# W2's staging tile, loaded and scaled in two halves

### What does this kernel compute?

```python
def sq_relu_mlp(h, w1, w2):
    return jnp.square(jax.nn.relu(h @ w1)) @ w2

x = x + mod[:, :, 5] * sq_relu_mlp(modulate(x, norm2_g[l], mod, 3), mlp_w1[l], mlp_w2[l])
```

### Which lines change?

The stage of W2 is loaded by two transfers of 512 KB. For sets 0 and 1 they follow each other; for sets 2 to 14 the first is issued right after the store of the fourth W2 piece of the set before, the second where the whole load stood; for set 15 both stand where the whole load stood. The two halves signal different semaphores (set 1 excepted: one semaphore, whose full count both halves wait for), and GpSimd waits for each half before it scales that half.

```diff
--- before.py
+++ after.py
@@ -576,7 +576,7 @@
 
         REUSED = {"w1_keep0": ("ada_in0", 16), "w1_keep1": ("ada_in1", 16), "w1_keep2": ("ada_in2", 16), "w1_keep3": ("ada_in3", 16),
                 "w1_keep4": ("F_in0", 128), "w1_keep5": ("F_in1", 128), "w1_keep6": ("F_in2", 128),
-                "w1_st": ("Gh0", 48), "w1_st2": ("Gh1", 48), "w2_st": ("Gh2", 32), "w2_st1": ("rgw_in", 64),
+                "w1_st": ("Gh0", 48), "w1_st2": ("Gh1", 48), "w2_st": ("Gh2", 32), "w2_st1": ("rgw_in", 64), "w2_sth": ("stage_in2", 32),
                 "x_park": ("park_st0", 32), "x_re": ("park_st1", 32), "f_hi": ("wo_hi", 16), "f_lo": ("wo_lo", 16), "w2_m": ("wo_m", 16),
                 "a_sum": ("f_s2", 16), "x_sub": ("f_tr", 16), "comb": ("f_x1t", 16), "comb_d": ("f_x1", FFT2)}
 
@@ -600,13 +600,13 @@
 
             return view(38, [BLK]) if x == 1 else conv_consts[:].rearrange("p a b -> p (a b)")
 
-        def w2_stage_sem(x):
-
-            return "w2_st1" if x == 1 else "w2_st"
+        def w2_stage_sem(x, f):
+
+            return "w2_st1" if x == 1 else "w2_sth" if f else "w2_st"
 
         def w2_stage_count(x):
 
-            return 16 if x < 2 else 16 * x
+            return 32 if x == 1 else 16 if x == 0 else 16 * x
 
         VSEQ = (0, 1, 3, 4, 5, 2, 6)
 
@@ -946,8 +946,8 @@
                     sp.dma_start(dst, w1v[:, 4 * kh:4 * kh + 4, 256 * x + P * fh:256 * x + P * fh + P]
                                  ).then_inc(S("stage_in0") if x == 0 else late_sem(w1_stage_sem(x)), 16)
 
-            def load_w2(x):
-                sp.dma_start(w2_stage(x), w2v[:, 2 * x:2 * x + 2]).then_inc(late_sem(w2_stage_sem(x)), 16)
+            def load_w2(x, f):
+                sp.dma_start(w2_stage(x)[:, f], w2v[:, 2 * x + f]).then_inc(late_sem(w2_stage_sem(x, f)), 16)
 
             def keep_w1(x, op):
                 sp.wait_ge(S("g_lo"), w_count(x, op))
@@ -998,8 +998,9 @@
             sp.wait_ge(S("h_sq"), N5 + NT)
             sp.dma_start(m5bc, dr["mod25"][1:2, :].rearrange("o (a b) -> o a b", a=2).broadcast_to([P, 2, BLK])).then_inc(S("row_in"), 16)
             sp.wait_ge(S("s_lo"), 7 * (NT // 2))
-            load_w2(0)
-            load_w2(1)
+            for x in range(2):
+                for f in range(2):
+                    load_w2(x, f)
             for s in range(NSET):
                 last = s == NSET - 1
                 v = list(w2_order(s - 1)) if s else []
@@ -1009,8 +1010,10 @@
                     keep_w1(s + 1, op)
                 for q in v[3:4]:
                     keep_w2(s - 1, q)
+                if s >= 2:
+                    load_w2(s, 0)
                 if s >= 2 and last:
-                    load_w2(s)
+                    load_w2(s, 1)
                 for op in WSEQ[2:4] if not last else ():
                     keep_w1(s + 1, op)
                 for q in v[4:5]:
@@ -1740,8 +1743,8 @@
 
             def w2_scale(x):
                 st = w2_stage(x)
-                pool.wait_ge(*late(w2_stage_sem(x), w2_stage_count(x)))
                 for f in range(2):
+                    pool.wait_ge(*late(w2_stage_sem(x, f), w2_stage_count(x)))
                     pool.tensor_tensor(st[:, f], st[:, f], m5bc, ALU.mult).then_inc(late_sem("w2_m"), 1)
 
             def w2_t1(x):
```

### Where does the old version spend its time?

The page is one execution under the profiler, slowest core; times in us unless marked ns, Lnnn a source line. Parts: engine busy times, 40 slices in busy tenths (PEclk is TensorE's granted clock), DMA queues, the critical chain, the costliest instruction groups (busy, mean ns, idle before and its releaser), DMA issues.

```text
span 2619.0 us, 39469 instructions
## 1 busy us (share of the span) xinstructions
PE 2457.4 (94%) x14636; PEld 1353.0 (52%) x14636; DVE 1743.4 (67%) x3086; ACT 1050.1 (40%) x2078; POOL 601.8 (23%) x511
## 2 busy tenths in 40 slices
PE   7888989998899999989997899999999999999997
PEld 2445646554667868676453344444444444444443
DVE  6861545578768656556577888888896655556575
ACT  3844444366543423333454445444423322222212
POOL 0408545100000000022235443444341000000020
PEclk9999999999999999999998899999999999999999
DMA  7404323000100000130354444444527533333322
GB/s 236 132 15 140 101 85 93 18 25 9 28 19 19 17 18 18 34 106 25 79 179 141 161 165 169 141 154 156 177 80 283 200 105 98 108 101 102 99 74 65
DMA packets 176455, 260.26 MB, mean 99 GB/s; under 512 B 21320, under 2 KB 90952, under 8 KB 175608
## 3 DMA queue, kind: packets, MB, share of 16 engines
q1 hardware_dynamic: 171656, 240.95, 29.2%
q0 software_dynamic: 4608, 16.78, 2.0%
HBM read 179.18 MB, written 78.50 MB: 98 GB/s over the span
## 4 chain that ended last, share of the span: by engine, by line
PE 62%; issue 15%; DVE 11%; ACT 7%; POOL 3%; DMA 2%; SPq 0%; ACTq 0%; DVEq 0%; POOLq 0%
PE pb L2951 17%; PE pb L3050 14%; PE pb L329 12%; PE pb L2936 3%; PE pb L3065 3%; PE pb L2886 2%; DVE arena L2377 2%; DVE arena L2461 1%; PE pb L2563 1%; POOL MS L1716 1%; PE pb L338 1%; PE pb L295 1%; DVE arena L2279 1%; PE pb L2768 1%; DVE arena L2286 1%
## 5 line engine op out<-in xcount | busy, mean ns | idle before, releaser
L2951 PE MATMUL pb<-arena 128*128 128x512 f16 (+2 forms) x2760 | 594.0, 377 | 27.0 <-DVE arena L2425 16.2
L3050 PE MATMUL pb<-arena 128*128 128x512 f16 x2352 | 513.7, 379 | 4.5 <-DVE arena L2461 3.7
L2951 PEld LDWEIGHTS pb<-arena 128*128 128x128 f16 x2760 | 268.5, 99 | 347.9 <-DVE arena L2279 25.6
L329 PE MATMUL pb<-arena 128*128 128x512 f16 (+1 forms) x1944 | 413.0, 374 | 13.3 <-DVE arena L1920 4.5
L3050 PEld LDWEIGHTS pb<-arena 128*128 128x128 f16 x2352 | 229.0, 98 | 284.9 <-DVE arena L2461 12.3
L2461 DVE SCALAR_TENSOR_TENSOR arena<-pb,arena 128x512 f32<-128x512 f32 x432 | 293.0, 685 | 47.1 <-PE pb L3050 24.3
L329 PEld LDWEIGHTS pb<-arena 128*128 128x128 f16 x1944 | 191.5, 99 | 232.8 <-issue 20.2
L1545 ACT ACTIVATE pb<-pb 128x512 f32<-128x512 f32 x192 | 111.7, 582 | 202.0 <-DVE pb L2432 98.6
L338 PE MATMUL pb<-arena 128*128 128x128 f16 x2880 | 173.1, 221 | 6.8 <-ACT arena L1316 4.9
L338 PEld LDWEIGHTS pb<-arena 128*128 128x128 f16 x2880 | 168.2, 99 | 9.5 <-ACT arena L1316 5.1
L1780 POOL TENSOR_TENSOR arena<-arena 128x512 f32<-128x512 f32 x8 | 13.4, 1701 | 498.9 <-DVE arena L2461 498.9
(11 more groups left out here) (359 smaller groups left out, 3874.6 us busy)
## 6 DMA issues: line engine op xcount, KB each, us to landing
w1x<-arena SPq DMA_DIRECT2D x112, 256.0 KB, 2.1
arena<-w1x SPq DMA_DIRECT2D x112, 256.0 KB, 2.7
w2x<-arena SPq DMA_DIRECT2D x106, 256.0 KB, 2.1
arena<-w2x SPq DMA_DIRECT2D x106, 256.0 KB, 2.9
arena<-in_x SPq DMA_DIRECT2D x128, 128.0 KB, 3.9
arena<-in_ada_rest POOLq DMA_DIRECT2D x32, 512.0 KB, 3.9
arena<-in_mlp_w SPq DMA_DIRECT2D x64, 256.0 KB, 6.2
arena<-in_mlp_w SPq DMA_DIRECT2D x16, 1024.0 KB, 5.6
```

What stands on the lines that cost most here:

```text
L329: mm = pe.matmul(pb[:, bank(jb, b), 0:n], whl[:, (i + 1) % 2, KT * ws + k, :], hT[:, k, hs, t0:t0 + n], start=(k == 0 and m == 0), stop=(k ...
L2951: mm = pe.matmul(pb[:, up_bank(pas, s, j), c], (lo if ws else hi)[:, k, :], token_op(b, L // 2, c)[:, k, hs, :], start=(k == 0 and m == 0) ...
L3050: mm = pe.matmul(pb[:, 4 + at % 4, :], left[:, hs, P * tt:P * tt + P], right[:, ws, :], start=(e == 0 and m == 0), stop=(e == 1 and m == 2))
```

### How long did it take before?

| what | us |
|---|---|
| median of 3 runs (2623.98 to 2626.32) | 2626.21 |
| profiled execution, its own time | 2620.8 |
| its span | 2619.0 |
| TensorE matmul busy over the span | 2457.4 |
| TensorE matmul busy, 1400 to 1499 (MLP's first sets, clock 0.86) | 75.34 of 99.00 |
| the same, 1499 to 1974 (later sets of the first pass, clock 1.00) | 470.51 of 475.00 |
| VectorE busy, 1499 to 1974 | 408.14 of 475.00 |
| TensorE waits for VectorE's evictions, 1500 to 1990 | 3.7 + 0.5 |
| GpSimd idle before the W2 scale, until W2's transfer, 15 times | 192.6 |
| a 1024 KB transfer of MLP weights, issue to landing (median) | 5.6 |

### Faster or slower?

New time over old: 1.0051, so slower.

The changed kernel takes 2639.07 us (median of 5 runs, 2635.45 to 2645.05) against 2626.32 us for the kernel before (5 runs beside it, 2623.98 to 2628.39). The ratio is 1.0051, 95% interval 1.0037 to 1.0065: 12.75 us slower.

A forecast was written before the change was run, and what follows sets the result against it. TensorE was taken as the bound, its matmuls filling 470.51 of 475.00 us, with VectorE following closely. Later sets lose 0.8 x 13 = 10 us, the first set wins 2.3: 2633 us predicted, range 2620 to 2643.

The forecast's parts named there:

- Main cause: Sets 2 to 14, up product: GpSimd's early scale makes one VectorE split wait up to 2 us, and the first eviction with it.
- The landing of the half: Sets 2 to 14: the half transfer takes 3.5 to 4 us from issue at 1511.4; its scale starts near 1515.2, not 1527.4.
- The prediction's way to a faster kernel: Half lands 1 to 2 us later, scale falls into VectorE's wait for ScalarE: 2620 us; faster by over 0.2%: 0.20.
- The delay of VectorE: Sets 2 to 14: one split waits up to 2 us; the subtraction at the down product's end is no longer held (1.95 us).
- The net loss: Sets 2 to 14: 0.8 us of TensorE time lost per set, x 13 = 10 us.
- The loss at the start: Start of each down product, sets 2 to 14: about 1.5 us of TensorE time lost per set.
- the return of 0.7 us per set: End of each down product: perhaps 0.7 us of TensorE time comes back per set, as GpSimd finishes earlier there.
- The first set: First set: the first scale (about 2.35 us) fits under the second half's landing, about 2.3 us off the chain.

### Why was the prediction right, and where its sizes were off?

**Main cause, forecast and shown.** The prediction said that the scale of W2's early half would run on GpSimd while VectorE splits weights from SBUF, that a split would wait for it, and that the late first eviction would stop TensorE. The profile shows each step: a split of 0.68 us takes 2.85 us under a GpSimd instruction of 2.40 us, the first eviction comes 6.27 and not 4.11 us after the start of the down product, and over the first pass TensorE's waits for evictions grow from 4.2 to 18.2 us. With the early transfer kept and only the scale put back, the kernel took 2623.08 us; with one such GpSimd instruction per set added to the kernel before, and nothing else, it took 2647.52 us. So it is the place of that instruction that makes the change 12.75 us slower, not the transfer.

The Trainium skill, page "SBUF — State Buffer", section "SBUF: two separate sides", says that GpSimd and VectorE share one pair of SBUF ports as an exclusive lock, which the first to start holds to the end of its instruction, and that a VectorE instruction with two SBUF inputs needs it against a GpSimd instruction that reads SBUF. The trace agrees: the split with two SBUF inputs took 2.85 us where the scale had started 0.11 us before it; where a split had started 0.02 us before the scale, the split kept 0.69 us and the scale took 2.87; and where the scale ran after the splits, operations with one PSUM input kept 0.68 us beneath it.

**The landing of the half, slightly off, and a direction that hung on it.** The prediction expected a 512 KB transfer in 3.5 to 4 us, and the scale 3.8 us after the issue. In each of the 13 later sets VectorE starts a split of W1 4.50 us after the issue. In ten of them GpSimd started 4.27 to 4.45 us after the issue, just before that split, and held it up. The prediction's way to a faster kernel was a half that lands 1 to 2 us later, so that its scale falls into VectorE's own wait for ScalarE. In the other three sets that is what happened, with a start only 4.50 to 5.12 us after the issue: a later split was held for 2.2 to 2.3 us, VectorE's wait of 1.2 us took up most of it, the first eviction came 4.15 to 4.38 us after the start of the down product, and TensorE did not wait. So about 0.1 us in the landing decided a set. The forecast had seen the mechanism, but not how close the two ways lie; that most sets went the slow way was partly luck.

**The delay of VectorE, about right per set.** The prediction gave up to 2 us of delay per set on the splits, and less hold-up in the down product. From 1480 to 1980 us (some 13 sets) the W1 splits cost 25.1 us more, 1.9 per set, and the subtractions of the down products 13.7 less, 1.1 per set.

**The net loss, undersized.** The sum had 1.5 us of TensorE time lost per set at the start of a down product and 0.7 won back at its end, 0.8 x 13 = 10 us net. Measured were 14.0 us more of waits for evictions. The loss at the start was near: ten waits of 1.75 us, 17.5 us where 1.5 x 13 makes 19.5. The step that was mis-sized is the return of 0.7 us per set, 9.1 us in all: VectorE's time at the end of the down product did come back, but TensorE had waited only 4.2 us for evictions in these sets, and 0.7 us of that is left, so 3.5 us were won. In one set the wait at the end went only from 0.52 to 0.41 us.

**The first set, oversized.** The prediction took 2.3 us off the first set, the length of one scale hidden under the second half's landing. TensorE's wait fell by 0.5 us, from 7.44 to 6.94 (7.37 in the kernel with one GpSimd instruction added and the loads as before, 6.62 and 6.83 in two others that scale half by half, 8.30 in the one that awaits both halves before it scales). The first half came only 0.94 us sooner than the whole tile had (4.89 against 5.83 us after the issue), and the two scales took 5.12 us and not 4.66, as a W1 split now fell under them.

Both sizes erred to the fast side: 2633 us was predicted (its terms add up to 2634), 2639.07 measured, inside the range.

### What carries over to other kernels?

Before GpSimd work is moved into its idle time, look at what VectorE runs at that moment: under operations with two SBUF inputs it held VectorE up here (0.68 us became 2.85), under evictions from PSUM it did not (0.68 us stayed). The same instruction of 2.4 us, made to wait for the last split of the set before, was the difference between 2639.07 and 2617.30 us. Where such an instruction starts when a transfer lands, as here, some 0.1 us can decide which instruction it meets, so look at every set and not at one; a wait that fixes its place takes the chance out. How much a delay of VectorE costs is read from the slack of the PSUM banks: four banks of 1.31 us against a first eviction that ends 4.8 us after the start left about 0.45 us.

### What was not expected of the hardware?

Half a transfer took far more than half its time: 5.6 us (median) for 1 MB before, 4.3 us for 512 KB after. And a split with two SBUF inputs that waits for GpSimd ended 0.56 us after GpSimd's instruction, close to its whole 0.68 us, so, by these ends, nearly nothing of it had been done in the meantime.
